# Eight gate panels moved from the delta rule into the sample step, with the sample states read again in 16 pieces

## What was changed

Of the 32 gate panels, 24 stay in the delta rule (six per group rather than eight); eight run in the sample step. Panels are cut into sixths instead of thirds, so the same call `fill(1)` is now half as long. The four state panels are loaded into the ring behind gate panel 25, are released as soon as the sums have read them, and gate panels 26 to 31 and the DWA panels are loaded after them. For the update the states are read a second time, as 16 pieces of 128 x 512 (256 KB), into four small buffers `tbuf`, updated there and stored from there; all of this goes through GpSimd's queue.

```diff
+G_LATE = 2 * KD - 8
-R_STATE = S_DWA + R1
+R_STATE = S_GATE + G_LATE + 2 + R1
+HI_AT, LO_AT = (0, 1, 3, 4), (0, 1, 2, 4)
...
+def r_gate(q):
+    return At(S_GATE + q + (R1 if q < G_LATE + 2 else R2))
...
@@ sync queue: loads
             for q in range(2 * KD):
-                load(At(R1 + S_GATE + q), t["wgate"][q])
-            for k in range(N_STATE):
-                load(At(R_STATE + k), t["state"][k])
-            for k in range(N_STATE):
-                r = At(R_STATE + k)
-                sp.wait_ge(slot_done[r.slot(RAW)], (r.turn(RAW) + 1).val())
-                sp.dma_start(t["delta_s"][k], raw[:, r.slot(RAW), :]).then_inc(state_stored, 16)
-            sp.wait_ge(state_stored, 16 * N_STATE)
+                if q == G_LATE + 2:
+                    for k in range(N_STATE):
+                        load(At(R_STATE + k), t["state"][k])
+                load(r_gate(q), t["wgate"][q])
...
@@ GpSimd
-            pool.wait_ge(outer_used, HB // HG)
+            for c in range(4):
+                pool.dma_start(tbuf[c][:, :, :], columns(t["state"], c)).then_inc(state_loaded[c], 16)
+            pool.wait_ge(sample_o, 1)
             pool.dma_start(rot[:, :], t["rot"]).then_inc(rot_loaded, 16)
+            for c in range(HB // HG):
+                pool.wait_ge(outer_used, c + 1)
+                pool.dma_start(columns(t["delta_s"], c), tbuf[c % 4][:, :, :]).then_inc(state_stored[c % 4], 16)
+                if c + 4 < HB // HG:
+                    pool.wait_ge(state_stored[c % 4], 16 * (c // 4 + 1))
+                    pool.dma_start(tbuf[c % 4][:, :, :], columns(t["state"], c + 4)).then_inc(state_loaded[c % 4], 16)
...
@@ ScalarE, in a group of the delta rule, and in the sample step
                 for lv in range(LEVELS):
                     act.wait_ge(p1_ready, g * LEVELS + lv + 1)
                     act.activation(bD[:, :, :], heads(0), ACT.Copy).then_inc(p1_copied, 1)
-                    if q + 3 + lv < 2 * KD:
-                        split_hi(At(S_GATE + q + 3 + lv), R1)
-                    take_gate(q + 1 + lv)
+                    if lv in HI_AT:
+                        k = q + 1 + HI_AT.index(lv)
+                        split_hi(At(S_GATE + k + 2), r_gate(k + 2))
+                        take_gate(k)
...
+            late_hi(G_LATE + 1)
+            take_gate(G_LATE - 1)
+            wide_copy(wide, 0)
+            wide_copy(wide, 1)
+            late_hi(G_LATE + 2)
+            wide_copy(wide, 2)
+            take_gate(G_LATE)
+            wide_copy(wide, 3)
             act.activation(krow[0:HB, :], mp[0:HB, 0, 0:P], ACT.Copy).then_inc(k_row, 1)
             act.activation(drow[0:HB, :], mp[0:HB, 3, 0:P], ACT.Copy).then_inc(d_row, 1)
+            for q in range(G_LATE + 3, 2 * KD + 1):
+                late_hi(q)
+                take_gate(q - 2)
...
@@ VectorE, the 16 rounds of the sample step
+                if c == 1:
+                    late_lo(G_LATE + 3)
                 if c >= 1:
                     b = c - 1
+                    dve.wait_ge(state_loaded[b % 4], 16 * (b // 4 + 1))
                     dve.wait_ge(outer_ready, b + 1)
-                    r = At(R_STATE + b // HG)
                     for j in range(HG):
                         col = HG * b + j
-                        st = raw[:, r.slot(RAW), (col % 16) * P:(col % 16 + 1) * P]
+                        st = tbuf[b % 4][:, j, :]
                         ins = v.scalar_tensor_tensor(st, st, row3[:, 1, col:col + 1], heads(b % 4)[:, j, :], ALU.mult, ALU.add)
                     ins.then_inc(outer_used, 1)
+                    if b % 3 == 2:
+                        late_lo(G_LATE + 4 + b // 3)
-            split_lo(At(S_DWA), R2)
             split_lo(At(S_DWA + 1), R2)
+            for k in range(4):
+                dve.wait_ge(state_stored[k], 16 * HB // HG // 4)
...
@@ TensorE: fills per group were 2, 1, 3, then 1 and 2 in each level, 1, 1 (thirds)
-                fill(2)
+                fill(4)
-                fill(1)
+                fill(2)
-                fill(3)
+                fill(7)
...
-                        fill(2)
+                        fill(3)
...
+            fill(2)                                   # sample step: before its first sum
...
+                if j < N_STATE - 1:
+                    fill(2)                           # after each of three state sums
+            fill(2)
             state_fold(N_STATE - 1)
+            fill(4)                                   # before delta_ready
+            fill(3)                                   # before k_row, d_row
...
+                if c < HB // HG - 1:
+                    fill(2)                           # after each outer product
+            fill(1)
```

More of the change, by code:

```diff
@@ L332, in build @@
         dd = place("dd", [2, HG, P])
+        tbuf = [place(f"tbuf{k}", [HG, P]) for k in range(2)]
+        assert cursor[0] <= gdn + 4 * 8 * HG * P
+        tbuf += [place(f"tbuf{k + 2}", [HG, P], F32, small_at + 4 * HG * P * k, arena) for k in range(2)]
         qs = place("qs", [G, NT], F32, small_at, arena)
@@ L410, in build @@
         y_stored = sem("y_stored")
-        state_stored = sem("state_stored")
+        state_loaded = [sem(f"state_loaded{k}") for k in range(4)]
+        state_stored = [sem(f"state_stored{k}") for k in range(4)]
         act_link = sem("act_link")
@@ L515, in build @@
         picks_ready = sem("picks_ready")
-        wide_ready = sem("wide_ready")
         wide_copied = sem("wide_copied")
@@ L640, in _ @@
             sp.wait_ge(stored, 16 * 3)
+            for k in range(4):
+                sp.wait_ge(state_stored[k], 16 * HB // HG // 4)
             sp.wait_ge(k_stored, 16 * S)
@@ L671, in _, with columns @@
             pool.dma_start(t["delta_p"], St[:, :, :]).then_inc(stored, 16)
-            pool.wait_ge(outer_used, HB // HG)
-            pool.dma_start(rot[:, :], t["rot"]).then_inc(rot_loaded, 16)
+            def columns(x, c):
+                return x[c // HG][:, c % HG * HG * P:(c % HG + 1) * HG * P]
+            for c in range(4):
+                pool.dma_start(tbuf[c][:, :, :], columns(t["state"], c)).then_inc(state_loaded[c], 16)
+            pool.wait_ge(sample_o, 1)
+            pool.dma_start(rot[:, :], t["rot"]).then_inc(rot_loaded, 16)
+            for c in range(HB // HG):
[4 more added lines that the diff above has]
+                    pool.dma_start(tbuf[c % 4][:, :, :], columns(t["state"], c + 4)).then_inc(state_loaded[c % 4], 16)
             for sl in range(S):
@@ L699, in wide_copy @@
             def wide_copy(dst, n):
[L701 to L705, removed]
+                r = At(R_STATE + n) if n < N_STATE else r_cache(n - N_STATE)
+                act.wait_ge(slot_done[r.slot(RAW)], (r.turn(RAW) + 1).val())
                 if n >= 2:
@@ L902, in _ @@
                 n, hh = divmod(g, H // HG)
-                q = H * g
+                q = G_LATE // NG * g
                 act.wait_ge(diff_ready, g + 1)
@@ L908, in _ @@
                 act.activation(bD[:, :, :], bR[:, :, :], ACT.Exp, scale=-1.0).then_inc(decay_ready, 1)
-                split_hi(At(S_GATE + q + 1), R1)
+                split_hi(At(S_GATE + q + 1), r_gate(q + 1))
                 if g:
@@ L915, in _ @@
                 act.activation(bQT[:, :, :], heads(2), ACT.Copy).then_inc(qkt_copied, 1)
-                split_hi(At(S_GATE + q + 2), R1)
+                split_hi(At(S_GATE + q + 2), r_gate(q + 2))
                 take_gate(q)
@@ L928, in _, with late_hi @@
                    .then_inc(o_copied, 1)
-            take_gate(2 * KD - 1)
-            for j in range(N_STATE):
-                wide_copy(wide, j)
+            def late_hi(q):
+                split_hi(At(S_GATE + q), r_gate(q) if q < 2 * KD else R2)
+            late_hi(G_LATE + 1)
[6 more added lines that the diff above has]
+            wide_copy(wide, 3)
             act.wait_ge(k_turned, 1)
@@ L942, in _ @@
                    .then_inc(o_squares, 1)
-            split_hi(At(S_DWA), R2)
             split_hi(At(S_DWA + 1), R2)
+            take_gate(2 * KD - 1)
             def ahead(p):
@@ L1392, in _ @@
                 ch.link(v.tensor_tensor(bX[:, :, :], mask(C_ID), bX[:, :, :], ALU.subtract))
-                split_lo(At(S_GATE + q + 1), R1)
+                split_lo(At(S_GATE + q + 1), r_gate(q + 1))
                 dve.wait_ge(vt_turned, g + 1)
@@ L1403, in _ @@
                 for lv in range(LEVELS):
-                    split_lo(At(S_GATE + q + 2 + lv), R1)
+                    if lv in LO_AT:
+                        k = q + 2 + LO_AT.index(lv)
+                        split_lo(At(S_GATE + k), r_gate(k))
                     dve.wait_ge(xp_ready, g * LEVELS + lv + 1)
@@ L1420, in _ @@
                     ins.then_inc(rhs_ready, 1)
-                if g < NG - 1:
-                    split_lo(At(S_GATE + q + H), R1)
+                split_lo(At(S_GATE + q + G_LATE // NG), r_gate(q + G_LATE // NG))
                 dve.wait_ge(ds_ready, g + 1)
```

(37 more changed lines are left out.)

## What the kernel has to compute

```python
def gdn_recurrent(q, k, v, beta, g, s0):          # the sample step, 8 sequences x 8 heads
    def step(S, xs):
        qt, kt, vt, bt, gt = xs
        S = S * jnp.exp(gt)[..., None, None]
        kv = jnp.einsum('bhd,bhde->bhe', kt, S)
        delta = bt[..., None] * (vt - kv)
        S = S + jnp.einsum('bhd,bhe->bhde', kt, delta)
        return S, jnp.einsum('bhd,bhde->bhe', qt, S)
...
# prompt: gdn_chunked, the same recurrence in chunks, with a triangular solve per chunk and head
# gate_a, gate_b: 2 x 2048 columns of xn @ w_in, that is 32 weight panels of 2048 x 128
merged = jax.nn.sigmoid(gate_a) * (o_a @ p['w_proj_a'][l]) + jax.nn.sigmoid(gate_b) * (o_b @ p['w_proj_b'][l])
return merged @ p['w_out'][l], new_hist, s_new, new_kv     # s_new: 64 states of 128 x 128, an output
```

## The kernel as it stood

| what | value |
|---|---|
| time, median of 3 (lowest to highest) | 2985.5 us (2983.6 to 2986.86) |
| the profiled execution | 2983.18 us, span 2981.2 us |
| mean granted TensorE clock | 0.959 of full speed |
| TensorE matmuls busy | 2795.1 us, 94% of the span |
| VectorE, ScalarE busy | 1380.1 us (46%), 1050.9 us (35%) |
| chain that ended last: TensorE, DMA, VectorE, ScalarE | 86%, 7%, 3%, 3% |
| split on VectorE (L1082, 445 times), on ScalarE (L696, 445 times) | 2090 ns, 1752 ns mean |

### One profiled run, no edit

One profiled execution on the slowest core, in us unless ns is written; L12 is line 12 of the kernel. 1 busy time (PEld: TensorE's weight loads), 2 busy tenths in 40 slices (PEclk: granted clock), 3 DMA queues, 4 the chain that ended last, 5 costly groups with the idle time before them and its releaser, 6 DMA issues.

```text
span 2981.2 us, 52107 instructions
## 1 busy us (share of the span) xinstructions
PE 2795.1 (94%) x21861; PEld 2581.8 (87%) x21861; DVE 1380.1 (46%) x1714; ACT 1050.9 (35%) x1067; POOL 12.5 (0%) x32
## 2 busy tenths in 40 slices
PE   5799999999999898999996999979899999999998
PEld 2599989999999787899974999757699999999998
DVE  0444345434344665555555555343443445544444
ACT  1333333333334323433312444222343333333332
POOL 0000000000000000000000000000000000000000
PEclk8899999999999899999987999989899999999999
DMA  9665655656655676333324454766556545554443
GB/s 390 276 245 228 253 190 181 243 225 246 240 182 186 234 284 244 111 126 119 124 86 188 145 180 151 267 235 232 219 228 252 225 144 182 196 183 180 155 159 127
DMA packets 91656, 600.80 MB, mean 202 GB/s; under 512 B 10112, under 2 KB 10240, under 8 KB 32656
## 3 DMA queue, kind: packets, MB, share of 16 engines
q1 hardware_dynamic: 89296, 586.26, 52.8%
q0 software_dynamic: 1808, 11.55, 1.0%
q10 hardware_dynamic: 432, 1.21, 0.1%
HBM read 586.36 MB, written 12.62 MB: 201 GB/s over the span
## 4 chain that ended last, share of the span: by engine, by line
PE 86%; DMA 7%; DVE 3%; ACT 3%; issue 2%; DVEq 0%; ACTq 0%; SPq 0%
PE acc L1675 23%; PE acc L1676 22%; PE acc L1683 21%; PE mp L1733 4%; PE acc L1881 2%; PE acc L1876 2%; PE acc L1875 2%; DMA raw<-in_ada 2%; ACT whi L696 2%; DMA raw<-in_win 2%; DMA raw<-in_wout 1%; DVE wlo L1082 1%; PE mp L1760 1%; PE mp L1947 1%; PE mp L1939 1%
## 5 line engine op out<-in xcount | busy, mean ns | idle before, releaser
L1082 DVE TENSOR_TENSOR wlo<-raw,whi 128x2048 fp32r<-128x2048 f32 (+2 forms) x445 | 929.9, 2090 | 978.2 <-ACT whi L696 977.9
L696 ACT ACTIVATE whi<-raw 128x2048 fp32r<-128x2048 f32 (+2 forms) x445 | 779.2, 1752 | 1015.4 <-PE acc L1683 788.6
L1675 PE MATMUL acc<-xhi,whi 128*128 128x264 f32 x4048 | 1029.1, 291 | 32.5 <-ACT whi L696 32.5
L1676 PE MATMUL acc<-xlo,whi 128*128 128x264 f32 x4048 | 1014.3, 288 | 0.0
L1675 PEld LDWEIGHTS acc<-xhi,whi 128*128 128x128 f32 x4048 | 774.9, 191 | 107.7 <-issue 98.8
L1676 PEld LDWEIGHTS acc<-xlo,whi 128*128 128x128 f32 x4048 | 776.0, 192 | 0.2
L1683 PE MATMUL acc<-xhi,wlo 128*128 128x264 f32 x4048 | 529.8, 284 | 0.0
L1683 PEld LDWEIGHTS acc<-xhi,wlo 128*128 128x128 f32 x4048 | 504.4, 188 | 0.0
L1675 PE MATMUL acc<-uhi,whi 128*128 128x264 f32 x1408 | 360.6, 292 | 17.2 <-DVE ulo L1217 17.2
L1676 PE MATMUL acc<-ulo,whi 128*128 128x264 f32 x1408 | 353.7, 287 | 0.0
L1675 PEld LDWEIGHTS acc<-uhi,whi 128*128 128x128 f32 x1408 | 270.0, 192 | 18.8 <-DVE ulo L1217 17.8
(11 more groups left out here) (323 smaller groups left out, 1862.7 us busy)
## 6 DMA issues: line engine op xcount, KB each, us to landing
raw<-in_up SPq DMA_DIRECT2D x176, 1024.0 KB, 4.9
raw<-in_ada SPq DMA_DIRECT2D x144, 1024.0 KB, 6.5
raw<-in_down SPq DMA_DIRECT2D x128, 704.0 KB, 4.1
raw<-in_win SPq DMA_DIRECT2D x69, 1024.0 KB, 4.9
raw<-in_wgate SPq DMA_DIRECT2D x32, 1024.0 KB, 4.8
raw<-in_wout SPq DMA_DIRECT2D x16, 1024.0 KB, 7.5
raw<-in_wproj SPq DMA_DIRECT2D x24, 512.0 KB, 5.7
raw<-in_cache SPq DMA_DIRECT2D x12, 1024.0 KB, 6.0
```

Source lines behind the costliest of these rows:

```text
L696: act.activation(whi[:, s.slot(SPLIT), 0:width], raw[:, r.slot(RAW), 0:width], ACT.Copy)\
L1082: v.tensor_tensor(wlo[:, s.slot(SPLIT), 0:width], raw[:, r.slot(RAW), 0:width], whi[:, s.slot(SPLIT), 0:width].bitcast(F32), ALU.subtract)\
L1675: mm(dst, w, xh, start=starts and k == 0, stop=False)
L1676: mm(dst, w, xl, start=False, stop=False)
```

## Forecast, written ahead of the run

TensorE was taken to bound the delta rule, busy for all 75.0 us of a 75 us stretch. The terms -46.8 + 3 - 13 - 4 + 14 + 22 gave about -25, so 2960 us, range 2944 to 2977.

## On the chip

Change in run time: -0.17%.

The changed kernel takes 2979.18 us, the median of 20 runs (2972.41 to 2984.91), against 2984.57 us before in 20 runs of its own (2978.68 to 2988.58): a ratio of 0.9983 with a 95% interval of 0.9976 to 0.9989. It is faster, by about 5 us, not by 25. The profiled execution took 2978.66 us with a span of 2976.9 us; its mean granted TensorE clock was 0.964.

What follows compares the result with a forecast made beforehand.

Steps and rivals of the forecast that it cites:

- within 0.2%: Whole kernel: the outcome that its time changes by no more than 0.2% either way, chance 0.07.
- The rounds: Sample step's 16 rounds: GpSimd awaits each store before the next load, about 4 us a piece, about 54 us, +22.
- The need of TensorE in the rounds: Sample step's rounds: 31 sixths (30 us) and outer products at full clock (about 14 us) need some 44 us of TensorE.
- VectorE's share: Sample step's rounds: VectorE needs about the same as TensorE, 25.7 us plus seven splits of 2.1 us and its waits.
- The delta rule: Delta rule: eight gate panels less take 46.8 us out of TensorE's queue, less about 3 us of new waits.
- The gap and the cold start behind the sample step: After the rounds: the 13.0 us without a matmul goes (-13), and most of the DWA panels' cold start (about -4).
- Ahead of the rounds: Sample step before its rounds: 17 sixths of panels with somewhat faster sums cost about +14 us.
- The way to end slower: Rounds: small transfers land late among 1 MB loads, some 85 us, TensorE at half clock, about 2992 us; slower: chance 0.07.

## Review

### Why the prediction went the right way and was too far off

The forecast was 2960 us, about 25 us under the time before; the change gave about 5 us (a ratio of 0.9983, interval 0.9976 to 0.9989). That is 0.17%, inside the outcome "within 0.2%", which had been given a chance of 0.07. The main cause of what is missing is the second reading of the states: GpSimd's queue waits for each store to land before it issues the next load, 5.1 us a piece for twelve pieces, and that chain makes the 16 rounds of the sample step last 71.9 us. With the loads and stores of the rounds left out the rounds took 52.8 us and the kernel 2962.56 us; with all of them kept and only the wait put one piece later, 55.7 us and 2965.91 us. The kernel before took 2982.87 us beside these runs.

- **The rounds, forecast at about 54 us, or +22: the step that failed.** It named the right mechanism, a store awaited before each load, and mis-sized it: "about 4 us a piece, twelve times, plus start and end". It measured 5.1 us a piece, 61.1 us for the twelve, and 10.8 us for start and end: 71.9 us, or +38.2. The 4 us were worked out from one store of 512 KB that landed after 2.9 us, where little else moved. The twelve stores of this chain, of 256 KB, took 4.3 us on average; all but the first were issued half a microsecond behind a load of 256 KB. Of these eleven, four took about 3.6 us, three 3.9, and four 5.2 to 5.4; the last four were issued 1.8 to 2.8 us behind a 1 MB panel load, which every third round sets off as it splits a panel and frees its buffer. The Trainium skill, "DMA: Bandwidth & Descriptors", section "Anatomy of one DMA — SWDGE (gpsimd) path", puts a transfer issued by GpSimd at about 2.0 us plus its bytes at 436 GB/s; as an estimate that is 2.6 us for 256 KB. The trace does not agree under load: 4.6 us is the median of the 16 stores. With the traffic of the rounds left out, the fastest of the four stores that remained took 2.6 us, their median was 3.1.
- **The need of TensorE in the rounds, forecast at 44 us: too low.** It measured 52.8 us with the traffic gone, and TensorE was busy throughout. In that run a round takes 3.19 us: two sixths of a panel at 0.98 us, an outer product that holds TensorE for 1.05 us, and about 0.2 us at the change from one to the other; some 2.5 us more are the end of the sixths put ahead of the rounds. The sum took 14 us for the 16 outer products, 0.9 us each; the rows of the kernel before, 30.7 us of TensorE at clock 0.50, already make it 15.4. Even at 4 us a piece the rounds could thus hardly have been shorter than the 54 us forecast. VectorE's share was sized well: 25.7 us and seven splits of 2.1 us make 40.4, and it was busy for 40.7.
- **The delta rule, forecast at -46.8 us with 3 us given back: right.** It went from 279.6 to 235.0 us, so -44.6, with TensorE busy at clock 1.00 in all of a stretch of 58 us. Eight panels of three 1.95 us thirds came out because nothing but matmuls set its pace.
- **The gap and the cold start behind the sample step, forecast at -13 and -4: near, with some luck.** From the last update to the end of the first DWA panel it went from 19.6 to 1.2 us, so -18.4; the panel was already loaded, split and multiplied inside the rounds. It found room there because TensorE was waiting in the slow rounds. With the rounds shortened, 3.9 to 5.7 us of the panel came back behind them.
- **Ahead of the rounds, forecast at +14 from 17 sixths of panels: the size was near (+17.8), the content was not.** The step took the panels to be there when wanted. In the trace the load of gate panel 26 took 11.56 us, beside the first four loads of the second reading and the last state panel; ScalarE waited 9.1 us for it, the copy of the third state sum stood behind it in ScalarE's order, TensorE waited 3.8 us for that copy, and its next matmuls then came 0.22 us apart instead of 0.12. With those four loads issued later, and nothing else changed, the panel landed after 7.1 us, TensorE did not wait, the stretch took 23.6 us instead of 30.7 and the kernel 2971.33 us. Without this wait the term would have been about +11, and with the 2.5 us of its sixths that are counted with the rounds about +13, near the forecast.
- **The way to end slower, "6 to 7 us a piece" and a half clock, did not come, but it had the direction of the miss:** landing among 1 MB loads. The pace was 5.1 us a piece and the clock of the rounds 0.93.

The terms of the forecast add up to -25; with the measured ones, -44.6 + 17.8 + 38.2 - 18.4 = -7.0 us. Of the 18 us between the two sums the rounds make 16. Both waits lie in the order of GpSimd's queue: with both orders changed and the same bytes moved the kernel took 2959.53 us, a ratio of 0.9922 (0.9905 to 0.9939).

One point was only read, not tested: that a panel load in flight is what stretches four of the twelve stores. It rests on the times of the issues in the trace. That order, not bandwidth, set the rounds was tested: with the wait one piece later each transfer took longer (5.3 and 6.3 us median) and the rounds became shorter.

The Trainium skill, "DMA: Bandwidth & Descriptors", section "Issuing engines are not separate DMA queues", says that transfers started by different engines run on the same DMA engines and interleave. The trace agrees: with the loads of GpSimd beside it a panel load of the sync queue took 11.56 us, with these issued later 7.1 us.

### What to carry to other kernels

A queue that waits for a store before it issues the next load and the next store runs at one landing time and one issue per piece: here 5.1 us a piece with four buffers. The wait lies in the order of the program, so more buffers alone should not shorten it; that was not run. Put the wait one piece behind the store, so that the next store can be in flight, before adding buffers or making pieces smaller: here the rounds went from 71.9 to 55.7 us. Price such a chain with landings measured beside the other traffic of that stage, and let loads that are wanted late be issued after those that are wanted soon.

### What the runs showed of the hardware

- Stores of 256 KB issued by GpSimd landed after 3.1 us (median of four) where its queue moved nothing else in the rounds, 4.6 us (median of 16) where all but the last four were awaited in turn, among loads of 256 KB and 1 MB, and 5.3 us (median of 16) where the next could be issued before the last had landed. Although each was slower then, the rounds moved 232 GB/s instead of 180.
- A wait of TensorE of only 3.8 us, with nearly all the rest of the stretch busy, went with a granted clock of 0.89 over 30.7 us: behind it the matmuls came 0.22 us apart, the lower level of 1.2 GHz, for about 6 us, and 0.12 us after that. With the wait gone the clock was 1.00 throughout, and the stretch was 7.1 us shorter.
